# Raw products in the first unit of a gated stage, with normalized chunks of the second unit from GpSimd

**Trace summary.** The page is one execution under the profiler, slowest core; times in us unless marked ns, Lnnn a source line. Parts: engine busy times, 40 slices in busy tenths (PEclk is TensorE's granted clock), DMA queues, the critical chain, the costliest instruction groups (busy, mean ns, idle before and its releaser), DMA issues. The chain is left out here.

```text
span 3376.0 us, 63243 instructions
## 1 busy us (share of the span) xinstructions
PE 3096.5 (92%) x26611; PEld 2902.5 (86%) x26611; DVE 2324.5 (69%) x3472; ACT 1589.7 (47%) x2268; POOL 134.3 (4%) x152
## 2 busy tenths in 40 slices
PE   7679999889888899999988999999899998988899
PEld 6567777689888799999976999999699998878899
DVE  6568999767776467677578477775767677664544
ACT  4437777544552344444553344444644444432443
POOL 0010000000102000000000000000000001011000
PEclk8779999989999799999986999999899999988899
DMA  9347999757510267586420376774068586300442
GB/s 379 144 175 280 369 371 365 302 228 302 207 69 4 93 251 303 214 311 262 175 114 1 145 300 256 274 300 187 38 231 310 208 310 257 115 2 8 163 177 80
DMA packets 77527, 698.87 MB, mean 207 GB/s; under 512 B 8432, under 2 KB 12528, under 8 KB 55408
## 3 DMA queue, kind: packets, MB, share of 16 engines
q1 hardware_dynamic: 30928, 525.65, 39.7%
q10 hardware_dynamic: 42912, 157.31, 12.3%
q0 software_dynamic: 3456, 12.58, 1.0%
HBM read 691.31 MB, written 4.19 MB: 206 GB/s over the span
## 5 line engine op out<-in xcount | busy, mean ns | idle before, releaser
L1222 DVE TENSOR_TENSOR w_split<-ring,w_split 128x1024 fp32r<-128x1024 f32 x513 | 626.0, 1223 | 411.6 <-ACT w_split L1133 408.2
L1133 ACT ACTIVATE w_split<-ring 128x1024 fp32r<-128x1024 f32 x513 | 540.2, 1056 | 774.3 <-PE banks L1065 586.4
L1063 PE MATMUL banks<-u_split,w_split 128*128 128x256 f32 x2816 | 806.9, 287 | 27.3 <-DVE u_split L1282 21.5
L1064 PE MATMUL banks<-u_split,w_split 128*128 128x256 f32 x2816 | 804.3, 286 | 0.0
L1065 PE MATMUL banks<-u_split,w_split 128*128 128x256 f32 x2816 | 803.9, 285 | 0.0
L1063 PEld LDWEIGHTS banks<-u_split,w_split 128*128 128x128 f32 x2816 | 548.6, 195 | 31.2 <-DVE w_split L1222 16.5
L1064 PEld LDWEIGHTS banks<-u_split,w_split 128*128 128x128 f32 x2816 | 548.7, 195 | 0.0
L1065 PEld LDWEIGHTS banks<-u_split,w_split 128*128 128x128 f32 x2816 | 548.3, 195 | 0.0
L1063 PE MATMUL banks<-h_split,w_split 128*128 128x256 f32 x1408 | 398.7, 283 | 1.8 <-DVE w_split L1222 1.8
L1064 PE MATMUL banks<-h_split,w_split 128*128 128x256 f32 x1408 | 398.4, 283 | 0.0
L1065 PE MATMUL banks<-h_split,w_split 128*128 128x256 f32 x1408 | 398.4, 283 | 0.0
(11 more groups left out here) (479 smaller groups left out, 5026.9 us busy)
## 6 DMA issues: line engine op xcount, KB each, us to landing
ring<-stream SPq DMA_DIRECT2D x155, 3072.0 KB, 10.9
bufs<-ada ACTq DMA_DIRECT2D x296, 512.0 KB, 10.6
bufs<-ada POOLq DMA_DIRECT2D x23, 512.0 KB, 6.7
bufs<-ada SPq DMA_DIRECT2D x3, 2048.0 KB, 16.2
ring<-stream SPq DMA_DIRECT2D x2, 2688.0 KB, 9.6
bufs<-c_rows SPq DMA_DIRECT2D x9, 512.0 KB, 4.6
ring<-stream SPq DMA_DIRECT2D x1, 2704.0 KB, 13.6
ring<-stream SPq DMA_DIRECT2D x1, 2176.0 KB, 8.9
```

Source lines behind the costliest of these rows:

```text
L1063: pe.matmul(out, w(0), x(0), start=start, stop=False, skip_group_check=True)
L1064: pe.matmul(out, w(0), x(1), start=False, stop=False, skip_group_check=True)
L1133: nc.scalar.activation(w_split[:, slot, 0, :], piece(j, b), ACT.Copy).then_inc(high.sem, 1)
L1222: e = nc.vector.tensor_tensor(w_split[:, slot, 1, :], piece(j, b), w_split[:, slot, 0, :].bitcast(F32), ALU.subtract)
```

**Starting point.**

- time, median of 3 runs: 3367.13 us (3363.56 to 3368.33)
- profiled execution: 3377.83 us
- its span: 3376.0 us
- PE busy: 3096.5 us (92%)
- DVE busy: 2324.5 us (69%)
- ACT busy: 1589.7 us (47%)
- POOL busy: 134.3 us (4%)
- weight high part on ACT (L1133), 128x1024: mean 1056 ns, 513 times
- weight low part on DVE (L1222), 128x1024: mean 1223 ns, 513 times
- residual on DVE (L3837), 128x256: median 474 ns
- granted TensorE clock, 1384 to 1386 us: 1.00
- granted TensorE clock, 1386 to 1388 us: 0.78
- granted TensorE clock, 1388 to 1390 and 1390 to 1392 us: 0.50
- granted TensorE clock, 1392 to 1394 us: 0.51
- granted TensorE clock, 1394 to 1396 us: 1.00

**Reference program.**

```python
def rms_norm(x, g, eps=NORM_EPS):
    xf = x.astype(jnp.float32)
    y = xf * lax.rsqrt(jnp.mean(xf * xf, axis=-1, keepdims=True) + eps)
    return (y * g.astype(jnp.float32)).astype(x.dtype)
...
def adaln(x, g, shift, scale):
    return rms_norm(x, g) * (1 + scale[:, None, :]) + shift[:, None, :]

def swiglu(h, w_in, w_out):
    a, b = jnp.split(h @ w_in, 2, axis=-1)
    return (jax.nn.silu(a) * b) @ w_out
...
    for i in range(DEPTH_2):
...
        h = adaln(x, norm_g[i, 0], shift[:, 0], scale[:, 0])
        x = x + MACARON_W * gate[:, 0, None] * swiglu(h, ffn_w_in[i, 0], ffn_w_out[i, 0])
...
        h = adaln(x, norm_g[i, 2], shift[:, 2], scale[:, 2])
        x = x + MACARON_W * gate[:, 2, None] * swiglu(h, ffn_w_in[i, 1], ffn_w_out[i, 1])
```

**Patch.** At the three places both gated stages stand in one block. The first unit's up products are taken from x times gain without the norm (and with two more columns that hold the shift, so that a row has 258 columns); the inverse root is multiplied into the sums afterwards, and the product with the shift is added. The products of a chunk follow its residual addition. The second unit and all later ones use normalized chunks as before: GpSimd makes each in two operations, times gain and times inverse root, ScalarE adds the shift and writes the high part, VectorE the low part. The copy of c that the ada sums use is kept from the stage before and not loaded again. The other five gated stages keep their order.

```diff
...
+class RawInput:
...
+    def chunk_high(self, act, c):
+        core = self.core
+        act.wait_ge(self.ready.sem, self.ready.at(c + 1))
+        act.activation(self.split[:, 0, c, 0:SEQ], core.x[:, c, :], ACT.Copy, scale=core.gain[:, c:c + 1]).then_inc(self.high.sem, 1)
+    def chunk_low(self, dve, c):
+        core = self.core
+        dve.wait_ge(self.high.sem, self.high.at(c + 2))
+        dve.scalar_tensor_tensor(self.split[:, 1, c, 0:SEQ], core.x[:, c, :], core.gain[:, c:c + 1],
+                                 self.split[:, 0, c, 0:SEQ].bitcast(F32), ALU.mult, ALU.subtract).then_inc(self.low.sem, 1)
+    def square(self, act, c, ready=None):
+        act.wait_ge(self.ready.sem, self.ready.at(c + 1 if ready is None else ready))
+        act.activation(self.core.square_row(c), self.core.x[:, c, :], ACT.Square).then_inc(self.squared.sem, 1)
...
+    def token_sums(self, pe):
+        core, at = self.core, self.SUMS_COLUMN
+        for c in (0, 2, 4, 5, 6, 7):
+            if c < KC // 2:
+                pe.wait_ge(self.paired.sem, self.paired.at(c // 2 + 1))
+            else:
+                pe.wait_ge(self.squared.sem, self.squared.at(c + 1))
+            for t in range(2):
+                last = pe.matmul(core.psum[:, 4 + t, at:at + 1], core.square_row(c)[:, t * P:(t + 1) * P], core.const("ones")[:, 0:1],
+                                 start=(c == 0), stop=(c == KC - 1))
+        last.then_inc(self.summed.sem, self.summed.count(1))
...
+            def raw_products(b, slot, k):
+                return three(core.psum[:, (b + 2) % 4, 0:RAW], lambda part: w_split[:, slot, part, k * P:(k + 1) * P],
+                             lambda part: raw.split[:, part, k, :], start=(k == 0), stop=(k == KC - 1))
+            def first_raw_products():
+                for b in range(2):
+                    pe.wait_ge(low.sem, low.at(b + 1))
+                for k in range(KC):
+                    pe.wait_ge(raw.low.sem, raw.low.at(k + 2))
+                    for b in range(2):
+                        last = raw_products(b, b, k)
+                        if k == KC - 1:
+                            last.then_inc(piece_used.sem, 1)
+                raw.token_sums(pe)
+                pe.wait_ge(low.sem, low.at(3))
+                for k in range(KC):
+                    if k == KC // 2:
+                        pe.wait_ge(inverse.sem, inverse.at(1))
+                        for t in range(2):
+                            last = pe.matmul(spread_out[:, t, :], core.by_token[:, 2 + t:3 + t].to_broadcast([P, P]), core.const("ident"),
+                                             start=True, stop=True)
+                        last.then_inc(root_spread.sem, root_spread.count(1))
+                    last = raw_products(2, 2, k)
+                last.then_inc(piece_used.sem, 1)
+                pe.wait_ge(low.sem, low.at(4))
+                for k in range(KC):
+                    last = raw_products(3, 0, k)
+                last.then_inc(piece_used.sem, 1)
+            def second_up_products():
+                pe.wait_ge(evacuated.sem, evacuated.at(1))
+                for b in range(2):
+                    pe.wait_ge(low.sem, low.at(up_piece(1, b) + 1))
+                for k in range(KC):
+                    pe.wait_ge(u_low.sem, u_low.at(k + 1))
+                    for b in range(2):
+                        last = three(half(1, 0)[:, b, :], lambda part: w_split[:, b + 1, part, k * P:(k + 1) * P],
+                                     lambda part: u_split[:, part, k, :], start=(k == 0 and b == 0), stop=(k == KC - 1))
+                        if k == KC - 1:
+                            last.then_inc(piece_used.sem, 1)
+                for b in range(2, 4):
+                    up_block(1, 1, b)
 
...
+            if raw:
+                first_raw_products()
+                second_up_products()
+            else:
+                first_up_products()
+                up_products(1, 1)
             down_products(0, 1, first_unit=True)
 
...
+                if raw and j == 0:
+                    act.wait_ge(evacuated.sem, evacuated.at(1))
+                    for f in range(2):
+                        last = act.activation(silu_a[0][:, f, :], silu_a[0][:, f, :], ACT.Silu, bias=raw_shift[:, f:f + 1])
+                    last.then_inc(act_done.sem, 1)
+                    return
...
+            def u_high_part(c):
+                act.wait_ge(normed_ready.sem, normed_ready.at(c + 1))
+                act.activation(u_split[:, 0, c, :], normed[:, c % 4, :], ACT.Identity, bias=shift[:, c:c + 1]).then_inc(u_high.sem, u_high.count(1))
+            def start_raw():
+                loaded(0, 0)
+                act.wait_ge(y_done.sem, y_done.at(0))
+                high_part(0, 2, 2, 2)
+                raw.square(act, KC - 1, ready=0)
+                act.wait_ge(scaled.sem, scaled.at(1))
+                act.activation(core.by_token[:, 2:4], core.by_token[:, 2:4], ACT.Sqrt).then_inc(rooted.sem, rooted.count(1))
+                high_part(0, 3, 3, 0)
+                loaded(1, 1)
+                high_part(1, 0, up_piece(1, 0), 1)
+                act.wait_ge(root_spread.sem, root_spread.at(1))
+                act.activation(core.rstd[:].rearrange("p (a t) -> p a t", a=2), spread_out, ACT.Copy).then_inc(rstd_ready.sem, rstd_ready.count(1))
+                for c in range(2):
+                    u_high_part(c)
+                high_part(1, 1, up_piece(1, 1), 2)
+                for c in range(2, KC):
+                    u_high_part(c)
+                silu(0, 1)
+                h_high_part(0, 1)
+                high_part(1, 2, up_piece(1, 2), 0)
+                if odd:
+                    load_half(0)
+                high_part(1, 3, up_piece(1, 3), 1)
+                high_part(0, 4, down_piece(1, 0), 2)
+                high_part(0, 5, down_piece(1, 1), 0)
...
+                    if b and raw_next:
+                        act.activation(core.by_token[:, 6:7], core.const("zeros")[:, 0:1], ACT.Sqrt)
...
+            if raw_next:
+                raw_next.shift_high(act)
+                raw_next.chunk_high(act, 0)
+                for c in range(1, KC):
+                    raw_next.chunk_high(act, c)
+                    raw_next.square(act, c - 1)
...
+        if raw:
+            @block.gpsimd
+            def _(pool):
+                pool.wait_ge(rstd_ready.sem, rstd_ready.at(1))
+                for c in range(KC):
+                    if c >= 4:
+                        pool.wait_ge(u_low.sem, u_low.at(c - 3))
+                    pool.tensor_scalar(normed[:, c % 4, :], core.x[:, c, :], core.gain[:, c:c + 1], None, ALU.mult)\
+                        .then_inc(scaled_up.sem, scaled_up.count(1))
+                    pool.wait_ge(scaled_up.sem, scaled_up.at(c + 1))
+                    pool.tensor_tensor(normed[:, c % 4, :], normed[:, c % 4, :], core.rstd[:], ALU.mult)\
+                        .then_inc(normed_ready.sem, normed_ready.count(1))
...
+            def normed_low_part(c):
+                dve.wait_ge(u_high.sem, u_high.at(c + 1))
+                dve.scalar_tensor_tensor(u_split[:, 1, c, :], normed[:, c % 4, :], shift[:, c:c + 1], u_split[:, 0, c, :].bitcast(F32),
+                                         ALU.add, ALU.subtract).then_inc(u_low.sem, u_low.count(1))
+            def first_a():
+                dve.wait_ge(piece_used.sem, piece_used.at(2))
+                dve.tensor_copy(raw_shift[:, 0:2], core.psum[:, 2:4, SEQ])
+                dve.tensor_tensor(silu_a[0], core.psum[:, 2:4, 0:SEQ], all_rstd, ALU.mult).then_inc(evacuated.sem, evacuated.count(1))
+            def first_product(link):
+                dve.wait_ge(piece_used.sem, piece_used.at(4))
+                dve.tensor_copy(raw_shift[:, 2:4], core.psum[:, 0:2, SEQ])
+                link(dve.tensor_tensor(h_full, core.psum[:, 0:2, 0:SEQ], all_rstd, ALU.mult))
+                dve.wait_ge(act_done.sem, act_done.at(1))
+                for f in range(2):
+                    last = dve.scalar_tensor_tensor(h_full[:, f, :], h_full[:, f, :], raw_shift[:, 2 + f:3 + f], silu_a[0][:, f, :],
+                                                    ALU.add, ALU.mult)
+                last.then_inc(h_ready.sem, 1)
+            def start_raw():
+                link = chain(core, dve, "dve")
+                low_part(0, 2, 2, 2)
+                dve.wait_ge(raw.summed.sem, raw.summed.at(1))
+                dve.tensor_scalar(core.by_token[:, 2:4], core.psum[:, 4:6, RawInput.SUMS_COLUMN], 1.0 / D, NORM_EPS, ALU.mult, ALU.add)\
+                    .then_inc(scaled.sem, scaled.count(1))
+                dve.wait_ge(rooted.sem, rooted.at(1))
+                dve.reciprocal(core.by_token[:, 2:4], core.by_token[:, 2:4]).then_inc(inverse.sem, inverse.count(1))
+                low_part(0, 3, 3, 0)
+                low_part(1, 0, up_piece(1, 0), 1)
+                dve.wait_ge(rstd_ready.sem, rstd_ready.at(1))
+                first_a()
```

(165 more changed lines are left out.)

2 lines of the change are left out of this document (removed).

**Predicted.** Short ScalarE, VectorE and GpSimd chains, not TensorE's throughput, were taken to bound the three places. Early start given back, block 2 us later, perhaps 1 to 2 us clock: 3 times 3 to 4 us, about 10 slower, 3377 us (3360 to 3391).

**After the run.** Change in run time: +0.87%.

The changed kernel takes 3398.78 us (median of 5 runs, 3394.31 to 3406.41) against 3367.51 us before (5 runs). The ratio is 1.0087, with a 95% interval of 1.0072 to 1.0101: slower by about 30 us.

A forecast was written before the change was run, and what follows sets the result against it.

The forecast's parts named there:

- what GpSimd's work costs the second unit: Second unit's normalized chunks: GpSimd starts at about 1394 us, takes 11.5 us for eight, last u_high near 1406.
- The first raw product: Start of the next gated stage: first product on unnormalized chunks near 1383.8 us, residual adds starting at 1381.18.
- The first two up blocks: First unit of the next stage: first two blocks done at 1390 us instead of 1397.58, 7.5 us ahead.
- The eight up blocks: Unit 1 in the kernel before: eight up blocks take 33.9 us, of which 23 us is product time.
- GpSimd can start: Ahead of the second unit's chunks: GpSimd can start when 1/root is in SBUF, about 1394 us.
- Eight chunks in 11.5 us: GpSimd, second unit: two operations and their handover take 1.4 to 1.5 us a chunk, 11.5 us for eight.
- A tail of 6 us and a stall of 4.6 us behind the last chunk: Behind the last u_high: ScalarE and VectorE in series about 6 us, 1.4 us of products remain, TensorE stands some 4.6 us.
- Another 1 us for the DMA issues: Ahead of the last up block of unit 1: the ada issues cost another 1 us; block ends near 1419.
- The later ada parts: Later ada quarters may hold VectorE; named without a size.
- The low clock, 1 to 2 us: After TensorE's stall at each place: a low clock may cost 1 to 2 us more.
- The forecast's way to the other side: GpSimd needs only 1.0 us a chunk, clock stays up: each place gains 2 to 3 us, kernel 3359 us; faster 0.22.

**Why the prediction was right in direction and wrong in size.**

The main cause of the slowdown: the second unit's normalized chunks come from GpSimd at 1.72 us each (15.2 us for eight, with 5.8 us of products to hide them), and Silu, product, h parts and the next weight piece stand behind the last chunk in the in-order queues of ScalarE and VectorE (the tail), so TensorE stops for another 4.6 us. With VectorE making the chunks alone the kernel took 3379.2 us, with Silu, product, h parts and the next weight piece ahead of the last chunks alone 3382.9 us, with VectorE making the chunks and Silu, product and h parts ahead of the last ones 3368.5 us, against 3398.8 us as changed and 3368.5 us before on the same chip.

The prediction was 3377 us, slower, with a range of 3360 to 3391 us; measured were 3398.8 us. It allowed 3 to 4 us for each of the three places; they cost 9.3, 10.6 and 11.2 us. The step that failed is what GpSimd's work costs the second unit: it was to start at about +12.8 us and take 11.5 us for eight chunks, and it started at +15.0, +15.8 and +14.6 us and took 15.2, 14.8 and 15.7 us at the three places. Here and below "+" counts from the first residual addition of a place. Point by point, for the first place:

- The first raw product (of x without the norm) at +2.6 us: right, +2.63. The first two up blocks done at about +8.8: right, the last of their products starts at +9.0 (1384.14 less 1375.13).
- The eight up blocks were said to take 33.9 us before. That is counted from the last down product; from the first up product they take 26.9 us (1390.01 to 1416.86). The forecast does not use the figure.
- GpSimd can start at about +12.8 (1394 less 1381.18): wrong by 2.2 us, it starts at +15.05. The forecast gave no working for this time. What stands there in the trace: the sums of the squares, 24 matmul instructions of one column each, take 2.6 us of TensorE's own time (1384.26 to 1386.85) and VectorE waits for them; root and inverse follow, the spreading then starts only at 1388.59, behind products, and the copy of the inverse root at 1389.69.
- Eight chunks in 11.5 us: this is the term that was mis-sized most. They took 15.2 us, 3.7 more. The operation with a scalar was sized from one with a single column (0.36 us) plus a guess; it took 0.93 us for 256 columns, and 1.41 and 1.89 us where VectorE subtracted a weight piece at the same time.
- A tail of 6 us and a stall of 4.6 us behind the last chunk: right. From the start of ScalarE's high part of the last chunk to the first matmul behind the tail are 6.6 us, and the wait is 4.58 us.
- Another 1 us for the DMA issues that load ada (the operand of the ada sums) from ScalarE's queue, ahead of the last up block: not there. The last two up blocks took 7.5 us (1412.08 to 1419.58) instead of 5.8 us, mostly because the clock was at 1.2 GHz up to about 1415 us. The issues cost something later: in the next unit they stand behind the first four ada sums on VectorE and hold up what follows them in ScalarE's queue, at the third place for 4.16 us, and TensorE then waits 2.5 us. The forecast had named the later ada parts as a risk, without a price.
- The low clock, 1 to 2 us: right as a direction. It is at 1.2 GHz for 13.7, 17.1 and 13.7 us of the three places instead of 6.8, 6.8 and 10.2 us. An estimate of its price stands below.

The eighth up block ends 8.8 us later than before where 2.1 us were forecast. The 6.6 us between are 2.2 us (late start of GpSimd), 3.7 us (its pace) and 0.7 us behind it, where the low clock took more than the ada issues that were allowed for. That the block ended at 1419.58, close to the 1419 of the forecast, is chance: in this execution the place began 6 us earlier.

The forecast's way to the other side, 3359 us with GpSimd at 1.0 us a chunk and the clock up, was too hopeful. With one GpSimd operation per chunk (the gain left out, 0.98 us a chunk at the first place) and the low clock at 20.5 us of the three places instead of 23.9 before, the kernel took 3374.5 us, still 6.1 us more than the kernel before: the wait behind the last chunk stayed (3.6, 3.7 and 2.2 us).

Timeline at the third place in the changed kernel, ScalarE, and behind it TensorE's wait in that stretch:

```profile
2709.98 4.16 ACTq L1305 DMA_DIRECT2D bufs<-ada  x4
2714.26 1.06 ACT L1265 ACTIVATE w_split<-ring 128x1024 fp32r<-128x1024 f32 x1 [7.21 <-PE banks L1143]
```

```profile
PE banks L1141 <- DVE w_split L1421: 2.5, 1, 2.5
```

The high part of the next weight piece starts only when the four issues are through, at 2714.26. The releaser that the row names, a PE matmul, had been done by then: the slot was free one piece of 2.9 us after 2705.5, the end of the eighth up block, at about 2708.4 (an estimate).

What stays open: the exact share of the low clock in the 31 us. It adds 6.8, 10.2 and 3.4 us at 1.2 GHz at the three places. An estimate from the traces: TensorE was busy for 33.6 us of the low stretches in the changed kernel and for 17.9 us before, and at half the clock half of the 15.7 us more is lost, about 8 us in all, or a quarter of the slowdown. Clock and waits went together: the low stretches sum to 44.4 us as changed, to 34.1 us with either edit alone and to 10.2 us with both, and no run held one of them fixed.

**What to carry to other kernels.**

Work moved to a free engine is on the critical path as soon as others wait for it chunk by chunk: compare its time per chunk with the time of the work that it feeds (here 1.72 us against 0.72 us for six matmuls), and take the duration from a row of the same operation and size, or count it as unknown. Look at what stands behind the last chunk in the in-order queues: what is ready earlier (here Silu and the next weight piece) belongs ahead of it. Small reductions that filled an idle gap take time of their own once the gap is filled with products (here 2.6 us between products, read from the trace and not tried apart).

**What the runs showed of the hardware.**

- On GpSimd the multiplication of 128x256 by a scalar of each partition takes 0.93 us, longer than the one of two tensors of the same size with 0.73 us. It takes 0.93 us also where VectorE ran only an operation with one input from PSUM beside it.
- When the scalar operation starts during VectorE's weight low part (128x1024, both inputs in SBUF), it takes 1.89 us instead of 0.93, at each of the three places; in a run in which GpSimd made each chunk with one operation on two tensors, 0.73 us became 1.7 us in that position. The Trainium skill, "SBUF — State Buffer", section "Who interferes with whom", says that a VectorE instruction with two SBUF inputs contends with a GpSimd instruction that reads SBUF. The trace agrees for this pair. It shows no such price where VectorE's low part of a chunk (128x256, also two SBUF inputs) starts 0.6 us into the scalar operation: the scalar operation takes 0.93 us all the same, and the low part 0.48 us, as in the kernel before, where GpSimd did nothing at that time. Timeline of VectorE in the changed kernel at the first of these collisions:

```profile
1395.66 1.27 DVE L1421 TENSOR_TENSOR w_split<-ring,w_split 128x1024 fp32r<-128x1024 f32 x1 [0.46 <-ACT w_split L1265]
1396.85 0.69 DVE L1490 SCALAR_TENSOR_TENSOR u_split<-bufs,mod,u_split 128x256 fp32r<-128x256 f32 x1
```

VectorE's low part runs from 1395.66 to 1396.93; GpSimd's operation from 1395.83 to 1397.72 ends nearly 0.8 us after it. VectorE's next operation, behind it, takes 0.69 us instead of 0.48.
- Four DMA issues in a row on ScalarE's queue took 1.8 to 1.9 us in 57 of 62 cases in the changed kernel, 2.0 us in four and 4.16 us in one. Why that one took longer is not known.
